# Eight modulation tiles in each of three norm gaps, and the bias table built later in the front of a two-layer decoder step

## The diff under test

In each of the three gaps a second group of four modulation tiles (MORE, MORE2) follows the first. Their tiles are not loaded through the ring but into space that is free at that time (`more`), and the ring's order skips them (HOUSED, RINGS). The last four mlp tiles of each layer leave the MLP's up projection for the gap before it; mix tiles 16 to 23 of layer 1 stand in the gap between the layers, where 20 to 23 stood, and 16 to 19 leave the MLP. The first group's turn moves behind two steps of k of the dense matmuls that follow the gap, and the second group's behind the next dense tile. In the front the three bias matmuls move behind the last modulation turn and make 128 rows (the 16 heads, 8 times) instead of 16; the table then goes to DRAM in two stores of 128 rows instead of one of 16 rows repeated 16 times. The small inputs (`first`) are asked for after the second group, and the constants (`consts`) after the fourth.

```diff
-GAP2 = [some("mix", l + 1, 20, ADA_T) if l + 1 < DEPTH else [] for l in range(DEPTH)]
+GAP2 = [some("mix", l + 1, 16, 20) if l + 1 < DEPTH else [] for l in range(DEPTH)]
+
+MORE = [some("mlp", l, 20, ADA_T) for l in range(DEPTH)]
+MORE2 = [some("mix", l + 1, 20, ADA_T) if l + 1 < DEPTH else [] for l in range(DEPTH)]

 def mlp_tiles(l):
     dense = some("up", l, 0, UP_T) + some("down", l, 0, DOWN_T)
-    mix = some("mix", l + 1, 0, 20) if l + 1 < DEPTH else []
-    return dense[:4] + weave(dense[4:8], some("mlp", l, 20, ADA_T)) + weave(dense[8:60], mix) + dense[60:]
+    mix = some("mix", l + 1, 0, 16) if l + 1 < DEPTH else []
+    return dense[:8] + weave(dense[8:60], mix) + dense[60:]
...
 STREAM = FIRST + [t for l in range(DEPTH) for t in (*(INDEX[l] if l == 0 else []), *PROJ[l], *RINGED[l], *MIXOUT[l], *GAP[l],
-                                                    *MLP[l][4:], *GAP2[l])]
+                                                    *MORE[l], *MLP[l][4:], *GAP2[l], *MORE2[l])]
 PLACE = {t: n for n, t in enumerate(STREAM)}
+HOUSED = {t: i for l in range(DEPTH) for m in (MORE[l], MORE2[l]) for i, t in enumerate(m)}
+RINGS = [t for n, t in enumerate(STREAM) if t not in HOUSED and not RING <= n < len(FIRST)]
+RING_AT = {t: n for n, t in enumerate(RINGS)}
...
-        distb = big[0:H, 2048:2048 + NDIST]
+        distb = big[:, 2048:2048 + NDIST]
...
+        more = [[x[:, KD * P * m:KD * P * (m + 1)].rearrange("p (k m) -> p k m", k=KD) for m in range(4)]
+                for x in (big[:, 6 * KD * P:], zT[:, :, :].rearrange("p z t -> p (z t)"))]
...
@@ def dist_ps_at(c):
-            p0, (u0, u1) = 32 * (c // 2), DIST[c]
-            return bank[c % 2][p0:p0 + H, 0:u1 - u0]
+            u0, u1 = DIST[c]
+            return bank[(0, 1, 3)[c]][:, 0:u1 - u0]
...
@@ SyncE, behind the four spare loads of the up projection
+                for t in MORE[l]:
+                    load_more(t, 0)
                 for t in MIXOUT[l][RING:] + GAP[l]:
                     load(t)
@@ SyncE, in the MLP
+                        if MORE2[l] and d in (53, 55, 56, 57):
+                            load_more(MORE2[l][max(0, d - 54)], 1)
@@ ScalarE, front
-            for dst, src in first:
-                act.dma_start(dst, src).then_inc(ld_first, 16)
             act.wait_ge(ld_cond, 16)
             act.activation(sgm[:], cT[:], ACT.Exp, scale=-1.0).then_inc(sig_exp, 1)
...
             for g in range(4):
                 ada_out(FIRST[4 * g + 3])
                 if g == 1:
-                    act.wait_ge(zeroed, 2)
-                    for dst, src in consts:
-                        act.dma_start(dst, src).then_inc(ld_const, 16)
-                    act.wait_ge(lam_sum, 1)
-                    act.activation(ls[:], ls[:], ACT.Exp).then_inc(lam_exp, 1)
+                    for dst, src in first:
+                        act.dma_start(dst, src).then_inc(ld_first, 16)
+            act.wait_ge(zeroed, 2)
+            for dst, src in consts:
+                act.dma_start(dst, src).then_inc(ld_const, 16)
+            act.wait_ge(lam_sum, 1)
+            act.activation(ls[:], ls[:], ACT.Exp).then_inc(lam_exp, 1)
             act.wait_ge(dist_sb, 3)
-            act.dma_start(dist_s, bass.AP(distb.tensor, distb.offset,
-                          [list(distb.ap[0]), [0, REP], [1, NDIST]])).then_inc(st_dist, 16)
+            for e in range(STORES):
+                act.dma_start(dist_s[P * e:P * e + P, :], distb).then_inc(st_dist, 16)
@@ ScalarE, norm(j), behind the eight h activations
+                        ada_out((MORE, MORE2)[j][l][3])
@@ TensorE, ada_tile
+                elif t in HOUSED:
+                    j = 0 if t[0] == "mlp" else 1
+                    pe.wait_ge(ld_more[j], 64 * t[1] + 64 if j == 0 else 64 * t[1])
+                    tile = more[j][HOUSED[t]]
@@ TensorE, front
-                if n == 11:
-                    pe.wait_ge(ld_first, N_FIRST)
-                    for c, (u0, u1) in enumerate(DIST):
-                        pe.matmul(dist_ps_at(c), relb[:], big[0:34, u0:u1], start=True, stop=True).then_inc(dist_ps, 1)
             ada_turn(3)
+            pe.wait_ge(rel_again, 1)
+            for c, (u0, u1) in enumerate(DIST):
+                pe.matmul(dist_ps_at(c), relrep[:], big[0:34, u0:u1], start=True, stop=True).then_inc(dist_ps, 1)
             pe.wait_ge(zeroed, 2)
@@ TensorE, layer 1's first matmuls behind the gap
                     for k in range(KD):
+                        if k == 2:
+                            ada_turn(n)
                         h_wait(l, 0, k)
@@ TensorE, before the indexer's key matmuls
+                if l == 0:
+                    pe.wait_ge(dist_sb, 3)
@@ TensorE, gap before the MLP
                 for t in GAP[l]:
                     n = ada_tile(t)
-                if GAP[l]:
-                    ada_turn(n)
+                for t in MORE[l]:
+                    turned = ada_tile(t)
...
                 for k in range(KD):
+                    if k == 2:
+                        ada_turn(n)
                     h_wait(l, 1, k)
...
-                turned = None
                 for t in MLP[l][4:]:
@@ TensorE, gap behind the MLP
                 for t in GAP2[l]:
                     n = ada_tile(t)
-                if GAP2[l]:
-                    ada_turn(n)
+                for t in MORE2[l]:
+                    turned = ada_tile(t)
@@ VectorE, front
             first_h(0, 1, 2, 3)
             dve.wait_ge(ld_first, N_FIRST)
+            dve.tensor_copy(relrep[:].rearrange("k (r h) -> k r h", h=H),
+                            bass.AP(relb[:].tensor, relb[:].offset, [list(relb[:].ap[0]), [0, P // H], [1, H]])
+                            ).then_inc(rel_again, 1)
...
             ada_add(FIRST[11])
+            ada_add(FIRST[15])
+            dve.drain()
+            first_h(4, 5, 6, 7)
             for c, (u0, u1) in enumerate(DIST):
                 dve.wait_ge(dist_ps, c + 1)
                 dve.tensor_copy(distb[:, u0:u1], dist_ps_at(c)).then_inc(dist_sb, 1)
-            ada_add(FIRST[15])
-            dve.drain()
-            first_h(4, 5, 6, 7)
```

More of the change, by code:

```diff
@@ L134 @@
 REP = 16
+STORES = REP * H // P
 G = 32
@@ L284, in program @@
         relb = sb("relb", [34, H])
+        relrep = sb("relrep", [34, P])
         rep = sb("rep", [HI, 2 * HI * NT])
@@ L306, in program @@
         psel_at = [TP, 0]
-        dist_s = nc.dram_tensor("dist_sample", [H, REP, NDIST], F32, kind="Internal").ap()
+        dist_s = nc.dram_tensor("dist_sample", [REP * H, NDIST], F32, kind="Internal").ap()
         psf = ctx.enter_context(nc.psum_tensor("psf", [P, 8 * 512], F32))
@@ L325, in program @@
         ld_wki = sem("ld_wki")
+        ld_more = [sem(f"ld_more{j}") for j in range(2)]
         ld_late = {i: sem(f"ld_late{i}") for i in HOMED}
@@ L341, in program @@
         dist_sb = sem("dist_sb")
+        rel_again = sem("rel_again")
         sig_exp = sem("sig_exp")
@@ L487, in ring_at @@
         def ring_at(t):
-            n = PLACE[t]
-            return n if n < RING else n - len(FIRST) + RING
+            return RING_AT[t]
         def loaded(l, u):
@@ L501, in load @@
                 kind, l, i = t
[L502 to L506, removed]
+                r = ring_at(t)
+                if r >= RING:
+                    sp.wait_ge(tile_used, used(RINGS[r - RING]))
                 sp.dma_start(ring[:, r % RING].rearrange("p k m -> p (k m)"),
@@ L552, in load_c @@
                            (ld_ck, ld_cv)[half][u.s], which)
-            row = REP * NDIST
+            row = NDIST
             def load_bias(n):
@@ L561, in load_bias @@
                     sp.dma_start(sbias[e][at:at + NT, :],
-                                 bass.AP(dist_s.tensor, n * row + NT - 1, [[NDIST - 1, NT], [1, L]])).then_inc(ld_dist, 16)
+                                 bass.AP(dist_s.tensor, n * row + NT - 1, [[H * NDIST - 1, NT], [1, L]])).then_inc(ld_dist, 16)
                 elif n < HA + HB + 2 * HC:
@@ L566, in load_bias @@
                     sp.dma_start(sbias[r // HC][at:at + NT, :],
-                                 bass.AP(dist_s.tensor, (HA + HB + r // 2) * row + NT - 1, [[NDIST - 1, NT], [1, L]])
+                                 bass.AP(dist_s.tensor, (HA + HB + r // 2) * row + NT - 1, [[H * NDIST - 1, NT], [1, L]])
                                  ).then_inc(ld_dist, 16)
@@ L571, in load_bias @@
                     sp.dma_start(pbias[p0:P:P // REP],
-                                 bass.AP(dist_s.tensor, DIST0 - P - p0, [[NDIST - P // REP, REP], [row, H], [1, TP]])
+                                 bass.AP(dist_s.tensor, DIST0 - P - p0, [[H * NDIST - P // REP, REP], [row, H], [1, TP]])
                                  ).then_inc(ld_dist, 16)
@@ L600, in _ @@
                     if l == 0 and n == 3:
-                        sp.wait_ge(st_dist, 16)
+                        sp.wait_ge(st_dist, 16 * STORES)
                     if l == 0 and 0 <= n - 3 < N_DIST // 16:
```

(12 more changed lines are left out.)

## The computation

```python
def adaln(c, w, b):                      # w: 1024 x 3072
    m = jax.nn.silu(c) @ w + b
    sh, sc, g = jnp.split(m, 3, axis=-1)
    return sh[:, None], sc[:, None], g[:, None]

def run_layer(x, c, mixer, ...):
    sh, sc, g = adaln(c, w_ada_mix_l, b_ada_mix_l)
    h = x * (1 + sc) + sh
    o, state = mixer(split_heads(h @ w_in_l))
    x = layer_norm(DN_ALPHA * x + (1 + g) * (o @ w_o_l), ln1_g_l, ln1_b_l)
    sh, sc, g = adaln(c, w_ada_mlp_l, b_ada_mlp_l)
    h = x * (1 + sc) + sh
    f = jnp.square(jax.nn.relu(h @ w_up_l)) @ w_down_l
    return layer_norm(DN_ALPHA * x + (1 + g) * f, ln2_g_l, ln2_b_l), state
```

## The kernel as it stood

| | before |
|---|---|
| median of 3 runs | 1382.94 us (1381.61 to 1387.33) |
| profiled execution | 1387.83 us, span 1386.0 us |
| TensorE matmul busy | 1300.4 us, 94% of the span |
| VectorE / ScalarE / GpSimd busy | 496.0 / 258.4 / 59.6 us |
| mean granted TensorE clock | 0.978 of full speed |
| chain that ended last | PE 76%, DVE 9%, DMA 6% |
| DMA | 363.83 MB, mean 262 GB/s |

### Its profile

One profiled execution on the slowest core, in us unless ns is written; L12 is line 12 of the kernel. 1 busy time (PEld: TensorE's weight loads), 2 busy tenths in 40 slices (PEclk: granted clock), 3 DMA queues, 4 the chain that ended last, 5 costly groups with the idle time before them and its releaser, 6 DMA issues.

```text
span 1386.0 us, 23151 instructions
## 1 busy us (share of the span) xinstructions
PE 1300.4 (94%) x8038; PEld 809.5 (58%) x8038; DVE 496.0 (36%) x1444; ACT 258.4 (19%) x647; POOL 59.6 (4%) x265
## 2 busy tenths in 40 slices
PE   5988899988999999999999999999899999999998
PEld 2544356644566666666666444665456667767775
DVE  1102458876664111011112056777756411101113
ACT  0111124422213110000003212443220311100001
POOL 1000000000001000000001000000000100000000
PEclk9999899998999999999999999999899999999999
DMA  9989989999943768877863687999994366676663
GB/s 350 226 277 260 274 292 370 329 333 347 300 167 111 277 232 299 314 272 262 331 222 138 205 292 276 332 331 349 349 349 173 129 244 212 221 284 212 212 212 137
DMA packets 189646, 363.83 MB, mean 262 GB/s; under 512 B 22928, under 2 KB 140440, under 8 KB 187866
## 3 DMA queue, kind: packets, MB, share of 16 engines
q1 hardware_dynamic: 155040, 345.62, 72.4%
q10 hardware_dynamic: 34490, 16.74, 5.0%
HBM read 354.20 MB, written 58.40 MB: 298 GB/s over the span
## 4 chain that ended last, share of the span: by engine, by line
PE 76%; DVE 9%; DMA 6%; DVEq 3%; issue 2%; ACT 2%; SPq 2%; ACTq 0%
PE psf L1085 22%; PE psf L1524 19%; DMA ring<-in_tiles 5%; PE psf L1386 4%; PE psf L1436 4%; PE psf L1321 3%; PE psf L1277 3%; PE psf L1507 3%; PE psf L1102 2%; PE psf L1397 2%; PE psf L1132 1%; PE psf L1351 1%; PE psf L1164 1%; DVE ranks L1708 1%; DVEq L1711 1%
## 5 line engine op out<-in xcount | busy, mean ns | idle before, releaser
L1085 PE MATMUL psf<-hT,ring 128*128 128x320 f32 x1184 | 328.8, 437 | 3.5 <-DMA ring<-in_tiles 3.2
L1085 PEld LDWEIGHTS psf<-hT,ring 128*128 128x128 f32 x1184 | 224.0, 191 | 111.2 <-issue 15.9
L1524 PE MATMUL psf<-big,ring 128*128 128x320 f32 x1024 | 278.9, 433 | 4.1 <-DVE big L1981 2.1
L1524 PEld LDWEIGHTS psf<-big,ring 128*128 128x128 f32 x1024 | 193.5, 190 | 90.4 <-issue 5.5
L1981 DVE TENSOR_TENSOR big<-sq 128x320 f32<-128x320 f32 x64 | 31.5, 492 | 248.8 <-ACT sq L1054 248.5
L1622 DVE TENSOR_SCALAR rstd<-psf,adaT 128x256 f32<-128x256 f32 x32 | 15.4, 482 | 250.1 <-PE psf L1524 234.9
L1012 ACT ACTIVATE sq<-xT 128x320 f32<-128x320 f32 x32 | 15.0, 470 | 321.5 <-DVE xT L1626 321.5
L1386 PE MATMUL psf<-oT,ring 128*128 128x320 f32 x256 | 71.6, 435 | 2.2 <-DVE oT L1844 1.0
L1054 ACT ACTIVATE sq<-psf 128x320 f32<-128x320 f32 x64 | 28.0, 437 | 238.9 <-PE psf L1085 224.6
L1277 PE MATMUL psf<-big,qs 128*32 128x512 f32 x512 | 66.7, 616 | 3.7 <-ACT zT L858 2.2
L1321 PE MATMUL psf<-big,ptbuf 128*32 128x128 f32 x2048 | 65.9, 283 | 0.1
(11 more groups left out here) (212 smaller groups left out, 1303.3 us busy)
## 6 DMA issues: line engine op xcount, KB each, us to landing
ring<-in_tiles SPq DMA_DIRECT2D x266, 512.0 KB, 4.7
big<-in_cache_a SPq DMA_DIRECT2D x64, 768.0 KB, 7.2
out_cache_a<-in_cache_a SPq DMA_DIRECT2D x64, 768.0 KB, 6.2
big<-in_pool_bk SPq DMA_DIRECT2D x128, 192.0 KB, 5.3
big<-in_pool_bv SPq DMA_DIRECT2D x128, 192.0 KB, 6.9
big<-in_pool_cv SPq DMA_DIRECT2D x192, 64.0 KB, 5.4
big<-in_pool_ck SPq DMA_DIRECT2D x128, 64.0 KB, 4.5
big<-in_pool_ck ACTq DMA_DIRECT2D x128, 64.0 KB, 5.3
```

The lines of the kernel that those rows point to most:

```text
L1085: ins = pe.matmul(ps[:, 0:T], ring[:, s, k, :], rhs[:, k, :], start=k == 0, stop=k == KD - 1)
L1524: ins = pe.matmul(bank[6 + m % 2][:, 0:T], ring[:, s, k, :], uT[:, KD * q + k, :], start=q + k == 0, stop=q == 3 and k == KD - 1)
```

## Expected

It took TensorE, busy 94% of the span, as the bound. Gaps net 4.6 us, clock 1, ring tiles 0.5 and front 0.4 summed to 6.5 us off: 1376.5 us, 8 times in 10 between 1370.5 and 1382.0.

## Measured

New time over old: 0.9894, so faster.

The changed kernel takes 1369.31 us (median of 4 runs, 1368.74 to 1370.45) against 1383.23 us before (median of 4, 1381.61 to 1387.33): 13.9 us less, ratio 0.9894, 95% interval 0.9875 to 0.9914.

A forecast was written before the change was run, and what follows sets the result against it.

The forecast's parts named there:

- the mechanism of the gaps: In the three norms' gaps TensorE waits for VectorE's and ScalarE's chain; work moved there from dense stretches is gained once.
- the tiles taken out: 12 modulation tiles of 0.52 us leave the dense stretches over three gaps: 6.2 us, net 4.6 us after the turns.
- the clock behind the gaps: 64 matmuls behind a gap: a fuller gap may keep the granted clock up; 1 us counted of 3.4.
- the front's 0.4 us: Front: bias matmuls (1.89 us) fill TensorE's idle 1.80 us; some 4 us of delay eats most, 0.4 us left.
- a delay on ScalarE's queue: Front: ten constants and two stores issue later, ahead of eight key loads before the first evictions; some 4 us of delay.
- The fit: First gap: four more tiles, 422.08 to 424.15 us, just fit before the up matmul, at most 0.3 us to spare or lose.
- three turns: Each gap's turn, about 0.55 us behind other matmuls, now stands between dense matmuls; 1.6 us come back over three gaps.
- ring waits: MLP: fewer ring tiles waited for, 0.5 us gained.
- TensorE's wait of 1.8 us: Front: TensorE idles 1.80 us for h, and the bias matmuls (1.89 us) move into that time.
- The way to the other side: Key loads start 8 us later, evictions slip 6 us, extra 2 MB costs 2 us per layer: 1387 us; slower 0.06.

## Looking back

### Why the prediction was wrong

It forecast 6.5 us off (1376.5 us) and 13.9 came. The direction was right, and so was the mechanism of the gaps, the three stretches in which TensorE waits for a norm's chain: work put there leaves the dense stretches, and the clock behind the gap stays up. Two of their terms were too small (the tiles taken out, the clock behind the gaps), and the front's 0.4 us was wrong in its mechanism too: a delay on ScalarE's queue was set against the gain there, and it did not come. The main cause of the outcome is the gaps: with the gaps' part of the change alone the kernel took 1374.2 us against 1383.1 (ratio 0.9942, 0.9923 to 0.9961, or 8.0 us), and with the front's part alone 1379.0 us (0.9975, 0.9944 to 1.0005, or 3.5 us, an interval that just holds no change).

1. The fit. It said that a second group of four modulation tiles just fits between the first group's copy and the arrival of h. Right: from the sums of the norm to the first dense matmul the second gap took 7.61 us before and 7.62 after.

2. The tiles taken out. It counted 12 tiles at 0.52 us, less three turns (a group's four transposes) at 0.55, plus 0.5 us for ring waits, 5.1 us in all. Too small. In the MLP of layer 1 four tiles fewer saved 2.3 to 2.4 us (276.8 to 276.9 us in the five profiles without the change in the gaps, 274.5 in the three with it), so a tile among dense matmuls costs 0.59 us and not the 0.52 of its own group. The MLP of layer 0 took 277.2 to 280.9 us in four kernels whose TensorE and ring order there is that of before (mean 279.0), and 271.6, 272.0 and 272.3 in three with the tiles moved: 7.0 us less on average. Eight tiles at 0.59 and one turn fewer at 0.44 give 5.2 of it. TensorE's idle time in that stretch fell from 3.7, 2.5, 2.4 and 1.2 us (mean 2.5) to 1.05, 1.15 and 1.7 (mean 1.3), another 1.2; the remaining 0.6 is not explained. Fewer tiles through the ring by themselves brought nothing that the time shows (ratio 1.0002, 0.998 to 1.0024). The three turns among the dense matmuls behind the gaps cost 0.44 us each; the fourth, in layer 1's projection, lies in a stretch that took 112.2 us before and after. So 7.0 + 2.4 - 1.3 = 8.1 us stood where 5.1 was forecast.

3. The clock behind the gaps. It named 3.4 us as possible and counted 1. Some 3.2 us came. Behind the first and the third gap the 64 dense matmuls took 19.15 and 19.02 us at granted clocks of 0.91 and 0.92; they now take 17.90 and 17.91 with a turn of 0.44 in them, at 1.00. The cause was tested by itself: with matmuls of no use put into the gaps and nothing taken out, the same stretches took 17.5, 17.3 and 17.5 us at 1.00, and the kernel became 3.7 us faster (0.9973, 0.9954 to 0.9992). In all nine stretches behind gaps filled by tiles, over three kernels, the clock was 1.00 as well. Behind unfilled gaps it was 0.91 or 0.92 in seven of twelve, over four kernels; at 1.6 to 1.7 us a fall that is some 2.9 us per execution on average, against the 3.2 of the one profile. The Trainium skill reports in "TensorE: Matmul & The Clock Gate", section "A second HAM failure mode: psum-queue depth-cycling", a bf16 kernel in which TensorE was idle for short times between groups of matmuls, frequently enough that its clock swung between its two levels. The traces here agree in this: no single idle time in the gap before was longer than 1.48 us, and the clock still fell.

4. The front, up to the indexer's key matmuls. It forecast that ScalarE's queue would hold up its first evictions by 4 us, and left 0.4 us of gain. The only gain that it named was TensorE's wait of 1.8 us, so the 0.4 does not follow from its own terms. The delay did not come: ScalarE's eight key loads start at 49.01 us in both kernels and take 4.77 us in place of 9.05, and its first eviction starts at 53.88 us and not at 58.17. With the bias table's move alone the key loads did start 4.7 us later (53.73), but took 4.54 us, and the first eviction began at 58.37, 0.2 later than before. Up to the indexer's key matmuls the front gained 5.2 us (56.0 to 50.8; 5.5 with the front alone). The bias table's move by itself brought 1.8 us of that, as forecast, and the rest, 3.4 us, came only in the kernels whose constants are asked for later; the prediction had nothing for it. Of these 3.4 us, 3.0 lie in the first half of the queries: 11.86 us at a mean clock of 0.74 with the bias table's move alone, 8.85 at 1.00 with the whole change and the small inputs asked for early. With the small inputs asked for early again, the kernel took 1367.4 us, and the queries started at the same 42.08 us, so that part brought nothing: with the small inputs asked for late, TensorE began the first half of the queries 5.6 us earlier (18.97 us against 24.58), then lost 3.0 us to waits for two tiles, and the rest to the low clock (a mean of 0.76 from 27.80 to 42.07 us, against 1.00 for the same work). Of the 5.2 us the time shows 3.5 with a wide interval. What the constants' later loads do, less traffic for the tiles or a clock that falls at a cheaper moment, was not separated.

5. The way to the other side, two megabytes of second-group tiles loaded ahead of the output projection's last tiles, did not happen. On the chain that ended last, the first of these tiles took 3.46 us to arrive in layer 0 and 3.48 in layer 1 before, and 3.56 and 3.52 after.

The terms of the stretches, 8.1 in point 2, 3.2 in 3 and 5.2 in 4, add up to 16.5 us against 13.9 (medians) to 14.6 (ratio) by the times; what takes up the difference is open. The part between the indexer's keys and the end of the first gap took 364.1 to 371.3 us over the profiles of kernels that are the same there, and its counterpart in layer 1 340.5 to 343.9 us; differences of 3 us there, of either sign, say nothing of the change.

### What to carry to other kernels

When TensorE waits in short pieces for a norm's chain, price the gap twice: by the idle time that work can fill, and by the granted clock of the stretch behind it; matmuls of no use are a cheap test of the second. Price a piece of work that leaves a dense stretch by what its neighbours lose with it (0.59 us here) and not by its own duration in a group (0.52 us). An earlier start in front of transfers that land no sooner is worth nothing, so look for the first wait on a DMA behind it.

### What the hardware did that was not expected

- More matmuls made the kernel faster: some 2 us of useless ones in each of three gaps took 3.7 us off.
- The gap that is followed by the low clock is not fixed. In the kernel before it was the first and the third of three; with only the loads changed it was the second and the third, and with the bias table moved only the first. Each fall cost 1.6 to 1.7 us in 64 matmuls.
- In the front the two halves of the queries took 10.24 and 10.30 us before, and 11.86 and 8.88 with the bias table moved: the loss against 8.88 was 2.8 us in the one case and 3.0 in the other. With the front untouched and only later loads changed they took 11.86 and 8.85, so how the loss is split does not hang on the bias table.
- ScalarE's table load and first activation stood behind seven DMA issues on its queue: the table load began at 5.88 us before and at 2.33 without them.
